# A hybrid backbone step: adaLN and down-projections by halves, rotations inside the key up-projection, end decays last in a block

### What does this kernel compute?

```python
def ada(cond, w, b):                                   # w: 1024 x 6144, six blocks of 1024 columns
    m = jax.nn.silu(cond) @ w + b
    return m.reshape(cond.shape[:-1] + (N_MOD, D_MODEL))   # shift, scale, gate, shift, scale, gate

# layer 0
hp = rmsnorm(xp, norm_mix[l]) * (1.0 + mp[..., 1, :]) + mp[..., 0, :]
cq = rmsnorm(h @ w_dq, q_norm)                         # 1024 -> 512
q = jnp.einsum('btc,chd->bthd', cq, w_uq)              # 16 heads of 64 + 32
kv = h @ w_dkv                                         # 1024 -> 256 + 32
ckv = rmsnorm(kv[..., :KV_LORA], kv_norm)
qr_s = apply_axial_rope(qr_s, cos[:, None], sin[:, None])  # latent tokens alone
kr_s = apply_axial_rope(kr_s, cos, sin)
k_nope = jnp.einsum('bsc,chd->bshd', ckv, w_uk)
v = jnp.einsum('bsc,chd->bshd', ckv, w_uv)
p = jax.nn.softmax(s.astype(F32) * scale, axis=-1)

# layer 1, for each chunk of 16 tokens, both directions
b = jnp.cumsum(lc, axis=1)
qi, ki = qc * jnp.exp(b - b_mid), kc * jnp.exp(b_mid - b)
o = einsum(where(mask, qi ki, 0), vc) + (qc * jnp.exp(b)) S
S = jnp.exp(b_last)[..., None] * S + einsum((kc * jnp.exp(b_last - b)), vc)
```

### What does the change do?

1. Ada blocks are loaded in the order 0, 2, query down-projection, 1, 3, key down-projection. The first group of four becomes two groups of two, (0, 2) and (1, 3): a shift and a scale block each, which modulate row blocks 0 to 3 and 4 to 7. TensorE does the query down-projection's first half after the first group, then the products of the second, and the first half of the key down-projection; the second halves follow.
2. The five rotation matmuls stand after the fourth of the eight key up-projections, in banks 5, 6, 7, 4 and 5. VectorE does all five rotations ahead of the copies of the value up-projection, and none among the softmax heads.
3. In the recurrence the exponential of the end decays (`to_ends`, ScalarE) is moved behind the copies of scores and outputs, and the multiplication by it (`edges`, VectorE) behind both `keys_out` of a block.

```diff
-        ADA_GROUPS = (tuple(range(4)), tuple(range(4, 10)), tuple(range(10, 16)), tuple(range(16, 22)), (22, 23))
-        ADA_BANKS = ((6, 7), (6, 7), (2, 3), (2, 3), (5, 6))
+        ADA_GROUPS = ((0, 2), (1, 3), tuple(range(4, 10)), tuple(range(10, 16)), tuple(range(16, 22)), (22, 23))
+        ADA_BANKS = ((6, 7), (6, 7), (6, 7), (2, 3), (2, 3), (5, 6))
...
-        add_ada(*range(4))
+        add_ada(0, 1)
         add(("dq",), kmaj(a["mla_w_dq"][0], slice(0, QL)))
+        add_ada(2, 3)
...
-        ROT_BANK = (bank[0], bank[1], bank[5], bank[7], bank[3])
+        ROT_BANK = (bank[5], bank[6], bank[7], bank[4], bank[5])
...
-            for step in (1, 2, 3):
-                ada_products(step)
+            ada_products(1)
             ada_turn(0)
...
+            query_down(True)
+            ada_products(2)
+            ada_products(3)
+            ada_turn(1)
+            for part in range(3):
+                key_down(part, range(0, DC // 2))
+            query_down(False)
+            key_down(0, range(DC // 2, DC))
             norm_sums(1, QL // P, cq_sq)
-            chunk_product(bank[2][:, T:2 * T], w, slice(P, 2 * P), hT, DC).then_inc(cq_ready, 1)
+            key_down(1, range(DC // 2, DC)).then_inc(cq_ready, 1)
             norm_spread(1)
-            last = chunk_product(bank[3][0:QK, 0:T], w, slice(KVL - NOPE, KVL + ROPE), hT, DC)
-            last.then_inc(cq_ready, 1)
+            key_down(2, range(DC // 2, DC)).then_inc(cq_ready, 1)
...
+            def rotations():
+                pe.wait_ge(consts_in, 32)
+                pe.wait_ge(uk_taken, 1)
+                for j in range(5):
...
+                    if j == 3:
+                        pe.wait_ge(cacheT_taken, 1)
+                    if j == 4:
+                        pe.wait_ge(rot_taken, 1)
+                    mm(dst, con("rot", QK), src, True, True).then_inc(rot_ready, 1)
...
                 last.then_inc(uk_ready, 1)
+                if h2 == 3:
+                    rotations()
...
-            pe.wait_ge(uv_taken, 6)
-            pe.wait_ge(consts_in, 32)
-            for j in range(5):
...
-                mm(dst, con("rot", QK), src, True, True).then_inc(rot_ready, 1)
-
-            pe.wait_ge(cacheT_taken, 1)
+            pe.wait_ge(rot_taken, 4)
...
                         pe.wait_ge(krep, 2)
-                        pe.wait_ge(rot_taken, 2)
-                    if i == 4:
+                        pe.wait_ge(uv_taken, 6)
                         pe.wait_ge(rot_taken, 5)
...
-                if g == 0:
+                if g == 1:
+                    act.activation(pairs(gm_exp[:, now, :], NCH), sums4[:, :, :, P:P + NCH], ACT.Exp).then_inc(edge_exp, 1)
+
+            def to_ends(b):
+
+                if b // 4 == 0:
                     if b >= 2:
                         act.wait_ge(ro_done, b - 1)
-                    act.activation(edge[:, now, :], bank[3], ACT.Exp).then_inc(edge_exp, 1)
-                else:
-                    act.activation(pairs(gm_exp[:, now, :], NCH), sums4[:, :, :, P:P + NCH], ACT.Exp).then_inc(edge_exp, 1)
...
             exponentials(0)
+            to_ends(0)
             for b in range(8):
...
                 if b:
                     take_outputs(b - 1)
+                if b < 7:
+                    to_ends(b + 1)
...
-            ada_copy(0)
-            ada_add(0)
-            gains(0, 0, 1)
...
-            modulated_norm(0, rstd, 0, 0)
+            for half in range(2):
+                cs = slice(DC // 2 * half, DC // 2 * (half + 1))
+                ada_copy(half)
+                ada_add(half)
+                gains(0, 0, half + 1, cs)
+                modulated_norm(0, rstd, 0, 0, range(cs.start, cs.stop))
...
-            rotate(1)
+            for j in range(1, 5):
+                rotate(j)
+            for j in range(6):
+                t, half = j // 2, j % 2
+                dve.wait_ge(uv_ready, j + 1)
+                dve.tensor_copy(v_tok[:, t, 512 * half:512 * half + 512], bank[j % 4][:, :]).then_inc(uv_taken, 1)
...
-                if i in (0, 1, 2):
-                    rotate(i + 2)
...
+            def edges(b):
+
+                g, hq, n, now = b // 4, b // 2 % 2, b % 2, b % 2
+                qv, ev = q_in[:, now, 0:HQ * P], edge[:, now, :]
                 dve.wait_ge(edge_exp, b + 1)
...
             keys_out(0, 1)
+            edges(0)
...
                 if b < 7:
                     keys_out(b + 1, 1)
+                    edges(b + 1)
```

More of the change, by code:

```diff
@@ L559, in ada_rows @@
         def ada_rows(group):
-            return (ada_rows_start, ada_rows_mla, ada_rows_ffn, ada_rows_ffn, ada_rows_z)[group]
-        ROT_BANK = (bank[0], bank[1], bank[5], bank[7], bank[3])
+            return (ada_rows_start, ada_rows_start, ada_rows_mla, ada_rows_ffn, ada_rows_ffn, ada_rows_z)[group]
+        ROT_BANK = (bank[5], bank[6], bank[7], bank[4], bank[5])
         block = ctx.enter_context(nc.Block())
@@ L794, in _, with query_down @@
-            w = have(pe, ("dkv",))
-            chunk_product(bank[2][:, 0:T], w, slice(0, P), hT, DC)
+            def query_down(first):
+                w = have(pe, ("dq",))
+                for k in range(0, DC // 2) if first else range(DC // 2, DC):
+                    pe.wait_ge(h_ready, k + 1)
+                    for j in range(2):
+                        for m in range(2):
+                            last = mm(bank[j][:, T * m:T * m + T], w[:, k, P * (2 * j + m):P * (2 * j + m) + P], hT[:, k, :],
+                                      k == 0 and m == 0, k == DC - 1)
+                        if k == DC - 1:
+                            last.then_inc(cq_ready, 1)
@@ new lines, in _, with key_down @@
+            KEY_DOWN = ((bank[2][:, 0:T], slice(0, P)), (bank[2][:, T:2 * T], slice(P, 2 * P)),
+                        (bank[3][0:QK, 0:T], slice(KVL - NOPE, KVL + ROPE)))
+            def key_down(part, ks):
+                w = have(pe, ("dkv",))
+                dst, cols = KEY_DOWN[part]
+                for k in ks:
+                    last = mm(dst, w[:, k, cols], hT[:, k, :], k == 0 and part != 1, k == DC - 1)
+                return last
+            query_down(True)
+            ada_products(2)
@@ L821, in _ @@
                     norm_spread(2)
+            def rotations():
+                pe.wait_ge(consts_in, 32)
+                pe.wait_ge(uk_taken, 1)
+                for j in range(5):
+                    if j:
+                        src = qT[0:QK, 4 * j - 4:4 * j, P:T]
+                        dst = ROT_BANK[j][0:QK, :].rearrange("p (a b) -> p a b", a=4)
+                    else:
+                        src = kT[0:QK, 0, P:T]
+                        dst = ROT_BANK[j][0:QK, 0:P]
+                    if j == 3:
[3 more added lines that the diff above has]
+                    mm(dst, con("rot", QK), src, True, True).then_inc(rot_ready, 1)
             pe.wait_ge(nout, 2)
@@ L841, in _ @@
                 last.then_inc(uv_ready, 1)
-            pe.wait_ge(uv_taken, 6)
-            pe.wait_ge(consts_in, 32)
-            for j in range(5):
-                if j:
-                    src = qT[0:QK, 4 * j - 4:4 * j, P:T]
-                    dst = ROT_BANK[j][0:QK, :].rearrange("p (a b) -> p a b", a=4)
-                else:
-                    src = kT[0:QK, 0, P:T]
-                    dst = ROT_BANK[j][0:QK, 0:P]
-                mm(dst, con("rot", QK), src, True, True).then_inc(rot_ready, 1)
-            pe.wait_ge(cacheT_taken, 1)
+            pe.wait_ge(rot_taken, 4)
             for m in range(2):
@@ L874, in _ @@
                     pe.wait_ge(prob_ready, h + 1)
-                    if h == 1:
-                        pe.wait_ge(rot_taken, 5)
                     if h >= 2:
@@ L894, in _ @@
                     last.then_inc(ao_ready, 1)
-                if i % 2 and 4 + i // 2 < ADA_ENDS[1]:
+                if i % 2 and 4 + i // 2 < ADA_ENDS[2]:
                     ada_products(4 + i // 2)
                 if i == 14:
-                    pe.wait_ge(rot_taken, 4)
-                    ada_turn(1)
+                    ada_turn(2)
             pe.wait_ge(ao_taken, HEADS // 2)
@@ L947, in _ @@
                 if f == 10:
-                    ada_turn(2)
+                    ada_turn(3)
                 if f == nf - 1:
-                    ada_turn(3)
+                    ada_turn(4)
             ffn_out(nf - 1)
@@ L983, in _ @@
                 if j == 2:
-                    pe.wait_ge(ada_mod, 4)
+                    pe.wait_ge(ada_mod, 5)
                 if j >= 4:
@@ L988, in _ @@
                 if j == 2:
-                    ada_turn(4)
+                    ada_turn(5)
                 if j == 4:
-                    pe.wait_ge(ada_mod, 5)
+                    pe.wait_ge(ada_mod, 6)
                     pe.transpose(bank[7][0:DC * G, 0:P], mod[:, 1, DC * GATE_FFN:DC * GATE_FFN + DC, :].rearrange("p k g -> p (k g)"),
@@ L1286, in add_shift @@
                     act.wait_ge(h_scaled, SCALED_BEFORE[norm] + c + 1)
```

(56 more changed lines are left out.)

### What did one profiled run look like?

How to read it: one execution, slowest core, us unless ns; L and a number is a source line. 1 busy time by engine, 2 the same in 40 slices (tenths; PEclk the granted TensorE clock), 3 DMA queues, 4 the chain that set the end, 5 groups by cost and what they waited for, 6 DMA issues and landing times.

```text
span 1655.7 us, 23034 instructions
## 1 busy us (share of the span) xinstructions
PE 1595.2 (96%) x8967; PEld 1323.8 (80%) x8967; DVE 1157.9 (70%) x1079; ACT 976.4 (59%) x972; POOL 39.5 (2%) x39
## 2 busy tenths in 40 slices
PE   6998999999999879999999999999999999999997
PEld 4854789989789768888888888888888888888886
DVE  2136354444664674688888888888888888888988
ACT  2134243333573444676776767777777776867774
POOL 0000000000001010000000000000000000000001
PEclk8999999999899999799999999999999999999999
DMA  9658249766457016599999999999999999999994
GB/s 362 258 197 304 104 169 351 280 218 240 144 201 295 31 46 212 187 391 385 368 383 373 368 390 374 362 392 375 364 384 378 377 384 372 372 374 363 377 382 150
DMA packets 201346, 498.27 MB, mean 301 GB/s; under 512 B 8591, under 2 KB 12222, under 8 KB 186942
## 3 DMA queue, kind: packets, MB, share of 16 engines
q1 hardware_dynamic: 194030, 477.96, 78.1%
q0 software_dynamic: 3984, 14.17, 2.5%
q10 hardware_dynamic: 3264, 5.19, 0.8%
HBM read 485.60 MB, written 11.69 MB: 300 GB/s over the span
## 4 chain that ended last, share of the span: by engine, by line
PE 81%; DVE 8%; issue 4%; ACT 3%; DMA 3%; SPq 1%; DVEq 0%; ACTq 0%; POOLq 0%
PE banks L710 79%; DVE weights_low L2006 2%; ACT weights_high L1544 2%; PE banks L1185 1%; DMA ring<-in_w_ada 1%; DMA ring<-in_hg_w_f 1%; DVE ring L1956 1%; DVE hidden_low L2108 1%; DVE tokens_low L2019 1%; SPq L582 0%; DVE arena L2104 0%; DVE ring_rounded L1843 0%; PE banks L1154 0%; DVE hT L1688 0%; PE banks L880 0%
## 5 line engine op out<-in xcount | busy, mean ns | idle before, releaser
L2006 DVE TENSOR_TENSOR weights_low<-pieces,weights_high 128x2048 fp32r<-128x2048 f32 x336 | 754.2, 2286 | 130.9 <-ACT weights_high L1544 130.9
L1544 ACT CAST weights_high<-pieces 128x2048 fp32r<-128x2048 f32 x336 | 624.7, 1912 | 31.8 <-PE banks L710 24.9
L710 PE MATMUL banks<-weights_high,tokens_high 128*128 128x512 f32 x896 | 354.4, 396 | 0.7 <-DVE tokens_low L2019 0.7
L710 PE MATMUL banks<-weights_low,tokens_high 128*128 128x512 f32 x896 | 349.9, 391 | 0.0
L710 PE MATMUL banks<-weights_high,tokens_low 128*128 128x512 f32 x896 | 348.6, 389 | 0.0
L710 PEld LDWEIGHTS banks<-weights_low,tokens_high 128*128 128x128 f32 x896 | 168.2, 188 | 36.0
L710 PEld LDWEIGHTS banks<-weights_high,tokens_high 128*128 128x128 f32 x896 | 168.8, 188 | 33.7 <-issue 0.8
L710 PEld LDWEIGHTS banks<-weights_high,tokens_low 128*128 128x128 f32 x896 | 168.5, 188 | 33.6
L710 PE MATMUL banks<-weights_high,hidden_high 128*128 128x512 f32 x448 | 175.8, 392 | 3.0 <-DVE hidden_low L2108 3.0
L710 PE MATMUL banks<-weights_low,hidden_high 128*128 128x512 f32 x448 | 174.6, 390 | 0.0
L710 PE MATMUL banks<-weights_high,hidden_low 128*128 128x512 f32 x448 | 174.3, 389 | 0.0
(11 more groups left out here) (256 smaller groups left out, 2091.5 us busy)
## 6 DMA issues: line engine op xcount, KB each, us to landing
pieces<-in_moe_w SPq DMA_DIRECT2D x336, 1024.0 KB, 7.5
ring<-in_w_ada SPq DMA_DIRECT2D x24, 2048.0 KB, 9.9
ring<-in_ffn_w SPq DMA_DIRECT2D x15, 2048.0 KB, 9.4
ring<-in_hg_w_f SPq DMA_DIRECT2D x4, 2048.0 KB, 18.8
expert_rows<-arena POOLq DMA_DIRECT2D x9, 512.0 KB, 7.1
ring<-in_mla_w_o SPq DMA_DIRECT2D x2, 2048.0 KB, 8.0
ring<-in_hg_w_i SPq DMA_DIRECT2D x2, 2048.0 KB, 7.8
ring<-in_hg_w_q SPq DMA_DIRECT2D x2, 2048.0 KB, 8.3
```

What stands on the lines that cost most here:

```text
L710: return pe.matmul(o_, lhsT=l, rhs=r, start=start, stop=stop, skip_group_check=True)
L1544: act.copy(parts_hi[:, p % PARTS, :], raw[:, p % RAW, :]).then_inc(rounded, 1)
L2006: dve.tensor_tensor(parts_lo[:, p % PARTS, :], raw[:, p % RAW, :], parts_hi[:, p % PARTS, :].bitcast(F32), ALU.subtract).then_inc(split, 1)
```

### What were the times without the change?

| what | value |
|---|---|
| time, median of 3 runs | 1658.3 us (1654.8 to 1658.76) |
| time of the profiled execution | 1657.53 us |
| its span | 1655.7 us |
| TensorE (PE) busy | 1595.2 us, 96% |
| VectorE (DVE) busy | 1157.9 us, 70% |
| ScalarE (ACT) busy | 976.4 us, 59% |
| DMA | 498.27 MB, mean 301 GB/s |
| chain that ended last | PE 81%, DVE 8%, issue 4%, ACT 3%, DMA 3% |

### What was predicted before the run?

The prediction took TensorE's order to bound the kernel at all three places, counting idle time removed from its path: 1658.3 - 0 (start) - 6 (heads) - 5 (recurrence) = 1647 us, between 1641 and 1654 us.

### Did it help?

Change in run time: -1.1%.

The kernel after took 1638.88 us (median of 4 runs, 1633.69 to 1641.66), the kernel before 1656.55 us on the same chips (median of 4 runs, 1651.72 to 1658.76). The ratio is 0.9887, with a 95% interval of 0.9866 to 0.9909: 18.7 us less, 15.1 to 22.2. The profiled execution after has a span of 1638.1 us, against 1655.7 us.

The account below looks back on a forecast made before the run.

Parts of the forecast that it names:

- The start counted as nothing: Start: 2.75 us wait goes, second copy (0.86 us) and turn (1.88 us) come in; 0, give or take 2 us.
- The softmax heads at 6 us: First softmax heads: rotations moved under the key up-projection give back waits of 2.77 and 2.48 us and about 1 us around.
- The recurrence at 5 us: Recurrence: scores and keys go ahead of end decays; 0.6 to 1.5 us a block over some six blocks, 5 us.
- The way to the other side: Start twice and four recurrence blocks: new TensorE waits like 2.67 us, 16 us in all, ending near 1663 us; slower 0.04.
- That the later stages pass the gain on: Stages after the recurrence: they are TensorE's own and pass the gain on, with no term in the sum.

### Why the direction was right and the size too small

The main cause of the 18.7 us is VectorE's order at two places, each of which kept TensorE waiting. With the rotations alone moved off the softmax heads and into the key up-projection the kernel took 7.5 us less (ratio 0.9955, 0.9941 to 0.9969); with the edge multiplication alone moved behind the keys it took 6.5 us less (0.9961, 0.9949 to 0.9973), and 7.5 us less with the exponential of the end decays moved as well. The halves at the start alone brought 1.7 us, with an interval that includes nothing (0.9977 to 1.0004). These add up to 16.7 us, within the interval of the whole, 15.1 to 22.2 us.

The step that failed is the size of the sum's terms: 0 for the start, 6 for the heads and 5 for the recurrence, 11 us in all. No one of them lies outside the interval of the run that has its part alone (0.7 more to 3.8 less, 5.1 to 9.8, 4.6 to 10.1), but all three came out above the forecast and their sum lies outside that of the whole. Of the 8.1 us between 1647 and 1638.88 us, 1.8 are the base: the forecast started from a median of 1658.3 us, which a fourth run made 1656.55.

- *The start counted as nothing.* The sum was a first wait of 2.75 us gone against a second copy and a second turn of 1.88 us. The turn was mis-sized: 1.88 us was the row of a turn at the lower clock level (0.50), and after the change each of the two takes 1.05 us, at 1.00; the old turn itself takes 1.06 us in four of six profiles. The wait was one execution's too: over those six profiles TensorE waits 1.47 to 6.50 us for these transfers. The rest of the step held: the first wait went, the other two stayed, and the key down-projection's first half covered the second modulation. The stretch went from 66.17 to 63.88 us in the two profiles, and to 61.43 us with this part alone; but the old start varies by 4.5 us over six profiles, so how much of it the change brings, 0 to 4 us, stays open.
- *The softmax heads at 6 us.* The mechanism held: rotations of VectorE stood ahead of the first probabilities, TensorE waited for them, and of 2.77 and 2.48 us only 0.50 us is left. The term came out larger, 7.5 us in the time (5.1 to 9.8) and 7.2 in the heads' own stretch (49.36 to 42.16 us). The forecast added up the waits themselves and about 1 us around them. What the clock does to the rows behind them was left out: before, the ada block behind the two waits took 3.64 us at the lower clock, and 1.92 us without them. That this comes from the idle time is shown by a kernel that keeps both waits' causes and fills them with 2.40 us of useless products each: the block took 1.92 us there too, and the passage from the first scores to the third ada block was 16.71 us, with more work in it, against 18.92 before. After the change that passage takes 11.58 us (118.17 to 129.75 us): of its 7.3 us, 5.0 are waits (5.69 to 0.69 us), which the forecast had, and 2.3 shorter rows (13.23 to 10.89 us busy), most of them behind the waits, for which it had its 1 us.
- *The recurrence at 5 us, 0.6 to 1.5 us a block, TensorE's own turn limiting the first four.* This step missed the place, and with it the size: 7.5 us in the time (4.6 to 10.1), not from some six blocks alike. In the kernel after, the first four blocks gave 1.5 us (28.13 to 26.61 us), 0.4 a block, and the last four 6.3 us (36.20 to 29.93 us), 1.6 a block. The last four are the certain part, since with the old order they took 36.12 to 36.27 us in four profiles. In these the multiplication by the edge decays waited for outputs two blocks back, and both `keys_out`, which write the keys that TensorE's scores read, stood behind it; moved behind them it waits for nothing. The exponential, which the change moves in the first four blocks only, and its wait of 2.67 us on ScalarE, which the forecast took for a like cost, bring little: its move alone made the kernel 3.5 us slower (1.0021, 1.0011 to 1.0032), and VectorE's multiplication, still ahead of the keys, waits 3.35 us for it there. Whether it gains anything behind the other move is not shown: 7.5 us with both against 6.5 with the edges alone lies within the noise.
- *The way to the other side*, new waits of some 2.7 us at each copy and each front, was there and small: 0.82 us for the second copy, 0.39 and 0.88 us for the later end decays. A wait that the forecast did not have takes some of the gain back: TensorE, earlier in the recurrence, waits 2.96 us for the states of the latent tokens in place of 1.22.
- *That the later stages pass the gain on* held: the experts took 973.65 us before and 973.99 us after.

### What carries over to other kernels?

An instruction that waits holds all behind it on its engine: put the one whose input comes last, and whose result is needed last, at the end of its engine's turn, and look at the engines together, since a producer moved later (the exponential) cost 3.5 us while its consumer (the edges) stayed ahead of the keys. Price a wait on TensorE by itself and by the rows behind it: where they show the lower clock level, the wait's end is not the end of its cost. And take a row's time only with the granted clock that it ran at, or a turn at half the clock (1.88 us) gets forecast nearly twice as long as it comes out (1.05). Where the sum is as small as here, take the rows from several executions: the waits for the first transfers came out between 1.47 and 6.50 us.

### What did the runs show of the hardware that was not expected?

Waits of 2.77 and 2.48 us with 1.2 us of work between them (128.36 to 129.56 us) were followed by work at a granted clock of 0.58 (132.87 to 137.54 us before, 4.67 us of it); without them, or with useless products in them, that work ran at 1.00. The page "TensorE: Matmul & The Clock Gate" of the Trainium skill, in its section on HAM oscillation, describes a kernel that waits for data between pieces of work and starts each piece cold, at the lower clock level; these rows agree, 3.64 us cold and 1.92 us warm for the same ada block.

The same instructions meet the lower clock in the profile of one kernel and not in that of another. The last heads ran at 0.55 in the kernel after (152.63 to 162.43 us) and the heads as a whole at 1.00 with the rotations alone; the wait for the states was followed by outputs of 1.16 us in the kernel after (wait 2.96 us) and of 2.08 us with the edges alone (wait 3.75 us). In the heads that is 2 us between two profiles. At the start, where both the clock and the waits for the ada blocks differ, six profiles of the same instructions spread over 4.5 us, as much as one part of this change brings. So only repeated timing told which of the parts gain.
